# Pooling layers rebuilt in an eight-core decoder trunk: folded weights, running sums on VectorE, a re-ordered first layer and two gate tiles inside the pipelines

## What was changed

In the pooling layers the group weight is first multiplied by `pool_scale`, rounded to bf16 and then multiplied on TensorE with the output weight (`fold`); the product, divided by the window on ScalarE, is written over the output weight's slots. The output projection then acts on window sums minus window times h, which VectorE makes from `hT`: a running sum by `tensor_tensor_scan` for the windows 4, 8 and 16, a difference of neighbours for window 2. The history's sums come from a re-laid input by `tensor_reduce`. The banded matrices and the group tile's slot go. Layer 0 has its own schedule: the first eight `ada` tiles and the fold stand ahead of the pipeline, and blocks enter in steps of their own, with later `x` blocks loaded behind given weight tiles. In all layers a second gate/up tile runs inside the pipeline, and in the gMLP layers `v_mix` of a tile comes one tile later. `sq` has four buffers, not three.

```diff
-    early = [("grp", 0, 0)] + [("ada", 0, t) for t in range(8, 12)] + [("out", 0, t) for t in range(4)]
-    early += [("ada", 0, t) for t in range(12, 20)] + [("gate", 0, 0), ("up", 0, 0)]
-    early += [("ada", 0, t) for t in range(20, 24)]
+    early = [("out", 0, t) for t in range(4)] + [("ada", 0, t) for t in range(8, 20)]
+    early += [("gate", 0, 0), ("up", 0, 0)] + [("ada", 0, t) for t in range(20, 24)]
+    early += [("gate", 0, 1), ("up", 0, 1)]
...
-    def pipeline(stages, i=None, ada_steps=()):
-
-        for step in range(len(order) + len(stages) - 1):
+    def pipeline(stages, at=None, ada_steps=()):
+
+        if at is None:
+            at = lambda k, b: k + order.index(b)
+        last = max(at(k, b) for k in range(len(stages)) for b in order)
+        for step in range(last + 1):
             parts = []
             for k in reversed(range(len(stages))):
-                if 0 <= step - k < len(order):
-                    parts += stages[k](order[step - k])
+                for b in order:
+                    if at(k, b) == step:
+                        parts += stages[k](b)
             if step in ada_steps:
-                parts.append((ada_part(i, 4), 4, 0.1, 1.0))
+                parts.append((ada_part(0, 4), 4, 0.1, 1.0))
             weave(parts)
...
-    def norm_a(key):
-
-        return lambda b: [(squares(key)(b), 8, 0.0, 0.85), (sums(key)(b), 8, 0.12, 0.95)]
+    def norm_a(key, lo=0.0):
+
+        return lambda b: [(squares(key)(b), 8, lo, 0.8), (sums(key)(b), 8, lo + 0.2 * (1.0 - lo), 1.0)]
...
             for oc in range(9):
+                if b == order[0] and oc == 4:
+                    ada_need(i, 2)
                 if oc < 8:
                     p.outproj(i, b, oc)
-                    if b == order[-1] and oc % 2:
+                    if b == order[-1] and i % 2 and oc % 2:
                         free(("out", i, oc // 2))
-                if oc:
+                    if b == order[-1] and i % 2 == 0 and oc == 7:
+                        for t in range(4):
+                            free(("out", i, t))
+                if oc >= 4 and b == order[0] and i == 0:
+                    if oc == 4:
+                        for past in range(3):
+                            p.out_add(i, b, past)
+                    p.out_add(i, b, oc - 1)
+                elif oc and not (b == order[0] and i == 0):
                     p.out_add(i, b, oc - 1)
                 yield
...
+    def fold(i):
+        p.fold_scale(i)
+        for g in range(4):
+            p.fold(i, g)
+            p.fold_copy(i, g)
+            yield
+
     def pool(i):
         def units(b):
             if b == order[0]:
-                load(("grp", i, 0))
-                p.pool_hist(i)
                 p.sample_row(i)
+                p.sample_pool(i)
                 yield
-                p.pool_sample(i)
+            p.pool_diff(i, b, 0)
+            yield
+            for g in range(1, 4):
+                for c in (2 * g, 2 * g + 1):
+                    p.pool_sum(i, b, c)
+                    yield
+                p.pool_diff(i, b, g)
+                if b == order[-1] and g == 3:
+                    p.pool_last(i)
                 yield
-                p.sample_copy(i)
-                yield
...
+        return each(lambda b: 10 + (b == order[0]), 0.0, 0.9)(units)
 
     def v_rows(i):
-        late = []
+        queue = []
 
         def units(b):
             if b == order[0]:
                 for t in range(4):
                     load(("v", i, t))
-            for tt in cfg.parts(b) + [None] * (b == order[-1]):
-                tb = late.pop() if late else None
+            for tt in cfg.parts(b) + [None] * (2 * (b == order[-1])):
+                queue.append(tt)
+                ts = queue[-2] if len(queue) > 1 else None
+                tm = queue[-3] if len(queue) > 2 else None
                 if tt == "s":
                     plan.v_sample(i)
                 elif tt is not None:
                     plan.v(i, tt)
                 if tt is not None:
                     p.v_rows(i, tt)
-                    late.append(tt)
-                else:
+                elif ts is not None:
                     for t in range(4):
                         free(("v", i, t))
-                if tb is not None:
-                    p.v_stats(i, tb)
+                if ts is not None:
+                    p.v_stats(i, ts)
                 yield
-                if tb is not None:
-                    p.v_norm(i, tb)
+                if tm is not None:
+                    p.v_mix(i, tm)
+                if ts is not None:
+                    p.v_norm(i, ts)
                 yield
-                if tb is not None:
-                    p.v_mix(i, tb)
-                yield
-                if tb is not None:
-                    p.v_mixed(i, tb)
-                if tb == 0:
+                if tm is not None:
+                    p.v_mixed(i, tm)
+                if tm == 0:
                     p.v_last(i)
                 yield
-        return each(lambda b: 4 * (tiles(b) + (b == order[-1])))(units)
+        return each(lambda b: 3 * (tiles(b) + 2 * (b == order[-1])))(units)
...
-    def gates(i):
+    def gates(i, t, lo=0.0):
 
         def units(b):
             if b == order[0]:
-                load(("gate", i, 0))
-                load(("up", i, 0))
+                load(("gate", i, t))
+                load(("up", i, t))
             for fc in range(2):
-                p.gate_up(i, 0, 0, fc, b)
+                p.gate_up(i, 0, t, fc, b)
                 yield
-                p.gate_mul(i, 0, 0, fc, b)
+                p.gate_mul(i, 0, t, fc, b)
+                if b == order[-1] and fc:
+                    free(("gate", i, t))
+                    free(("up", i, t))
                 yield
-        return each(4)(units)
+        return lambda b: [(units(b), 4, lo if b == order[0] else 0.0, 1.0)]
 
     def ffn(i):
         for gi, grp in enumerate(cfg.ffn_groups):
             for t in grp:
-                if t:
-                    load(("gate", i, t))
-                    load(("up", i, t))
-                    for fc in range(2):
-                        for b in order:
-                            p.gate_up(i, gi, t, fc, b)
-                            p.gate_mul(i, gi, t, fc, b)
+                if t < 2:
+                    continue
+                load(("gate", i, t))
+                load(("up", i, t))
+                for fc in range(2):
+                    for b in order:
+                        p.gate_up(i, gi, t, fc, b)
+                        p.gate_mul(i, gi, t, fc, b)
                 free(("gate", i, t))
                 free(("up", i, t))
                 ada_ahead(i + 1, 2)
@@ -470,7 +487,7 @@
                 for b in order:
                     for unit in down(i, gi)(b):
                         pass
-                ada_ahead(i + 1, 1)
+                ada_ahead(i + 1, 3)
         return each(9, 0.0, 0.95)(down(i, len(cfg.ffn_groups) - 1))
...
-    p.load_pmat()
     p.condition()
     weave(norm_a((0, 0))(0))
-    ada_pop(4)
-    weave(norm_a((0, 0))(1))
-    ada_pop(4)
     before = later
     for i in range(cfg.DEPTH):
         n1 = [before, norm_a((i, 0)), norm_b(i, 0)]
-        n2 = [outproj(i), norm_a((i, 1)), norm_b(i, 1), gates(i)]
+        n2 = [outproj(i), norm_a((i, 1)), norm_b(i, 1), gates(i, 0), later, gates(i, 1)]
         if i == 0:
             plan.pool(i)
             p.pool_prep(i)
-            pipeline(n1[1:] + [pool(i), later] + n2, i, (3, 4, 5, 6))
+            ada_pop(8)
+            weave(norm_b(0, 0)(0))
+            for unit in fold(0):
+                pass
+            weave(norm_a((0, 0))(1))
+            held = {0: 0, 1: 0, 2: 1, 3: 2, 4: 2}
+            first = {0: lambda b: norm_a((0, 0), 0.6)(b), 1: lambda b: norm_b(0, 0)(b) if b else []}
+            stages = [first[0], first[1], pool(0), outproj(0), norm_a((0, 1)), norm_b(0, 1), gates(0, 0, 0.6),
+                      gates(0, 1)]
+            pipeline(stages, lambda k, b: max(k + b + held[b] - 2, 0), (2, 3, 4))
         elif i % 2 == 0:
             plan.pool(i)
             p.pool_prep(i)
             for t in cfg.ffn_groups[-1]:
                 load(("down", i - 1, t))
-            load(("grp", i, 0))
             for t in range(4):
                 load(("out", i, t))
-            early.extend([("gate", i, 0), ("up", i, 0)])
-            pipeline(n1 + [pool(i)] + n2)
+            early.extend([("gate", i, 0), ("up", i, 0), ("gate", i, 1), ("up", i, 1)])
+            folded = fold(i)
+            once = lambda b: [(folded, 4, 0.0, 1.0)] if b == order[0] else []
+            pool_first = pool(i)
+            pipeline([n1[0], n1[1], lambda b: n1[2](b) + once(b), pool_first] + n2)
         else:
             plan.gmlp(i)
             p.gmlp_prep(i)
@@ -527,7 +551,7 @@
                 load(("v", i, t))
             load(("u", i, 0))
```

(205 more changed lines are left out.)

178 lines of the change are left out of this document (45 added, 133 removed).

## The computation

```python
def _adaln(c, w, b):
    m = jax.nn.silu(c) @ w + b
    return jnp.split(m[:, None, :], 6, axis=-1)

def _pool_mixer(h_ext, valid_ext, w_grp, scale, w_out):
...
    for g, w in enumerate(POOL_WINDOWS):                 # windows 2, 4, 8, 16; 256 channels each
        lo, hi = g * POOL_GROUP, (g + 1) * POOL_GROUP
        s = cs[:, POOL_BUF + 1:, lo:hi] - cs[:, POOL_BUF + 1 - w:L + 1 - w, lo:hi]
        n = cv[:, POOL_BUF + 1:] - cv[:, POOL_BUF + 1 - w:L + 1 - w]
        groups.append(s / n[..., None])
    pooled = jnp.concatenate(groups, axis=-1) - hf[:, POOL_BUF:]
    pooled = pooled.reshape(B, T, len(POOL_WINDOWS), POOL_GROUP)
    mixed = jnp.einsum('btgc,gcd->btgd', pooled, w_grp.astype(jnp.float32))
    mixed = mixed.reshape(B, T, D) * scale.astype(jnp.float32)
    return mixed.astype(h_ext.dtype) @ w_out

def _run_group(...):
...
    for i in range(DEPTH):
        sh1, sc1, g1, sh2, sc2, g2 = _adaln(c, w_ada[i], b_ada[i])
        h = _rmsnorm(x, norm_mix[i]) * (1 + sc1) + sh1
        # layers 0, 2: out = _pool_mixer(...);  layers 1, 3: out = _gmlp_mixer(...)
...
        x = x + g1 * out
        h = _rmsnorm(x, norm_ffn[i]) * (1 + sc2) + sh2
        ff = (jax.nn.silu(h @ ffn_w_gate[i]) * (h @ ffn_w_up[i])) @ ffn_w_down[i]
        x = x + g2 * ff
    return _rmsnorm(x, norm_final), jnp.stack(new_pool), jnp.stack(new_v)
```

## Baseline

| | before |
|---|---|
| median time | 2720.9 us |
| profiled execution, its span | 2715.1 us |
| PE busy | 2533.3 us (93%) |
| DVE busy | 1148.9 us (42%) |
| ACT busy | 750.8 us (28%) |
| chain that ended last | PE 86%, DMA 4%, DVE 4%, ACT 3%, issue 2% |
| spans of the 8 cores | 2709.1 to 2715.1 us, mean granted clock 0.974 to 0.986 |

### One profiled run, no edit

How to read it: one execution, slowest core, us unless ns; L and a number is a source line. 1 busy time by engine, 2 the same in 40 slices (tenths; PEclk the granted TensorE clock), 3 DMA queues, 4 the chain that set the end, 5 groups by cost and what they waited for, 6 DMA issues and landing times.

```text
span 2715.1 us, 45640 instructions; the slowest of 8 cores (2709.1 to 2715.1 us)
## 1 busy us (share of the span) xinstructions
PE 2533.3 (93%) x16644; PEld 1484.3 (55%) x16644; DVE 1148.9 (42%) x2386; ACT 750.8 (28%) x1403; POOL 139.5 (5%) x267
## 2 busy tenths in 40 slices
PE   1678999999899999999999899999998999999997
PEld 0445555555565555655555555555556555555554
DVE  0554242333775523224268424223377552332427
ACT  2436101101541720110146610110154172011014
POOL 1000001000000000000000000100000000000000
PEclk9989999999999999999999899999999999999999
DMA  9663515425013233433511252442401221121203
GB/s 186 138 115 57 84 32 87 77 40 88 8 25 64 46 63 63 71 63 49 84 33 31 53 85 37 81 84 39 81 15 25 47 49 32 32 47 32 42 14 126
DMA packets 52996, 164.38 MB, mean 61 GB/s; under 512 B 4908, under 2 KB 14252, under 8 KB 52748
## 3 DMA queue, kind: packets, MB, share of 16 engines
q0 software_dynamic: 37872, 137.77, 30.7%
q1 hardware_dynamic: 14908, 23.68, 3.0%
HBM read 290.34 MB, written 10.68 MB: 111 GB/s over the span
## 4 chain that ended last, share of the span: by engine, by line
PE 86%; DMA 4%; DVE 4%; ACT 3%; issue 2%; DVEq 0%; ACTq 0%; POOL 0%; SPq 0%; POOLq 0%
PE ps L1017 22%; PE ps L1023 22%; PE ps L1035 21%; PE ps L1007 7%; PE ps L995 4%; PE ps L962 3%; DMA wsl<-t_ada 2%; PE ps L873 2%; DMA arena<-sp 1%; PE ps L861 1%; DVE wk L1355 1%; DVE tmp L1236 1%; PE ps L915 1%; ACT hT L1119 1%; DMA xT<-xt 1%
## 5 line engine op out<-in xcount | busy, mean ns | idle before, releaser
L1017 PE MATMUL ps<-hT,wsl 128*128 128x512 bf16 (+3 forms) x3520 | 702.7, 342 | 13.6 <-ACT hT L1119 13.0
L1023 PE MATMUL ps<-hT,wsl 128*128 128x512 bf16 (+3 forms) x3520 | 694.5, 341 | 0.0
L1396 DVE TENSOR_TENSOR wk<-ps,sq 128x512 bf16<-128x512 f32 (+3 forms) x440 | 258.8, 588 | 969.9 <-PE ps L1023 915.9
L1035 PE MATMUL ps<-wk,wsl 128*128 128x512 bf16 (+3 forms) x3520 | 636.4, 338 | 0.0
L1164 ACT ACTIVATE sq<-ps 128x512 bf16<-128x512 f32 (+3 forms) x440 | 226.4, 514 | 1421.1 <-PE ps L1017 1402.2
L1251 DVE SCALAR_TENSOR_TENSOR xT<-ps,mod,xT 128x512 f32<-128x512 f32 (+2 forms) x640 | 409.7, 641 | 301.4 <-PE ps L1035 225.3
L1017 PEld LDWEIGHTS ps<-hT,wsl 128*128 128x128 bf16 x3520 | 344.9, 99 | 292.2 <-issue 27.5
L1023 PEld LDWEIGHTS ps<-hT,wsl 128*128 128x128 bf16 x3520 | 347.8, 99 | 275.5 <-issue 5.8
L1035 PEld LDWEIGHTS ps<-wk,wsl 128*128 128x128 bf16 x3520 | 343.4, 98 | 267.4 <-issue 1.8
L1007 PE MATMUL ps<-wk,wsl 128*128 128x512 bf16 (+3 forms) x1280 | 250.8, 340 | 1.0 <-DVE wk L1297 1.0
L1092 ACT ACTIVATE sq<-xT 128x512 bf16<-128x512 f32 (+3 forms) x360 | 188.6, 537 | 221.8 <-PE ps L873 137.2
(11 more groups left out here) (77 smaller groups left out, 862.8 us busy)
## 6 DMA issues: line engine op xcount, KB each, us to landing
wsl<-t_ada POOLq DMA_DIRECT2D x96, 512.0 KB, 12.4
wsl<-t_gate POOLq DMA_DIRECT2D x44, 512.0 KB, 7.0
wsl<-t_up POOLq DMA_DIRECT2D x44, 512.0 KB, 9.4
wsl<-t_down POOLq DMA_DIRECT2D x44, 512.0 KB, 9.4
wsl<-t_out POOLq DMA_DIRECT2D x16, 512.0 KB, 10.5
xT<-xt SPq DMA_DIRECT2D x2, 2048.0 KB, 34.1
wsl<-t_v POOLq DMA_DIRECT2D x8, 512.0 KB, 10.8
wsl<-t_u POOLq DMA_DIRECT2D x8, 512.0 KB, 10.3
```

The costliest lines, as they stand in the source:

```text
L1017: ins = pe.matmul(ps[:, pg, 0:n], wcols(("gate", i, t))[:, k, fc * 128:(fc + 1) * 128], hT[:, k, span(b)], start=k == 0, stop=k == 7)
L1023: ins = pe.matmul(ps[:, pu, 0:n], wcols(("up", i, t))[:, k, fc * 128:(fc + 1) * 128], hT[:, k, span(b)], start=k == 0, stop=k == 7)
L1035: ins = pe.matmul(ps[:, p, 0:n], wrows(tile)[:, kk % 2, oc * 128:(oc + 1) * 128], wk[:, kk, span(b)], start=kk == 0, stop=kk == nk - 1)
L1396: dve.tensor_tensor(out=wk[:, wc, span(b)], in0=ps[:, banks.place.get(("up", i, t, fc, b), 0), 0:n], in1=sq[:, sq_ring.place.get(("silu", ...
```

## Expected

TensorE was taken to bound the kernel, busy 2533 of 2715 us. The sum was 2721 - 82 (work) - 30 (layer 0 idle) - 14 (gate tile) = 2595, lowered to 2588 us for layer 0's schedule, between 2545 and 2645.

## Measured

New time over old: 0.992, so faster.

The changed kernel is faster by 0.8%: its time over the time before is 0.992, 95% interval 0.990 to 0.994. The executions take 2697.5 to 2700.9 us, against 2720.8 to 2722.0 us before.

What follows compares the result with a forecast made beforehand.

Steps and rivals of the forecast that it cites:

- Net 80 to 85 us less TensorE work, and most of it should count.: Pooling layers 0 and 2: old products removed, folding matmuls added at 7 us a layer; net 80 to 85 us less work.
- VectorE gains 15 to 20 us a layer and stays just under TensorE.: Pooling pipelines: 45 to 55 us added a layer, 20.5 and 11.0 removed; VectorE, busy 126 of 180 us, stays under TensorE.
- 30 us less idle time in layer 0.: Layer 0's start stays transfer-bound; without banded matrices and old history loads, and two steps shorter, TensorE idles 30 us less.
- The second gate tile and the other fillers bring 12 to 15 us.: Other pipelines: the second gate tile fills gaps, such as 10 us in layer 1, perhaps bringing 12 to 15 us over three layers.
- Two thirds of its idle time lies in layer 0.: TensorE's idle time before: two thirds in layer 0 (82 us in the first 136, 24 next), nearly all the rest in pipelines.
- The way named to the other side: Scans cost twice a plain pass, VectorE limits both pooling pipelines, folded weight delays layer 0: about 2700 us; within 2% given 0.07.

## Afterwards

### Why the prediction was wrong

The prediction was 2588 us (2545 to 2645) and the kernel took about 2699. The direction was right and the size was not: 22 us were gained where 133 were forecast.

**Main cause.** Two losses ate what the change freed. The first is in the feed-forward part, which the prediction put at nothing without a reason. The change also raised `ada_ahead(i + 1, 1)` to `ada_ahead(i + 1, 3)` behind each down group. Three modulation tiles and the gate tile then fill the four slots that the down group leaves free, the up tile is issued only when the down group ends, and TensorE stands 4.4 to 4.9 us, six times, with clock dips behind it. Layers 0, 1 and 2 lose 15.4, 14.4 and 14.2 us, 44 in all. With those tiles spread over the gate tiles, and nothing else changed, the stretches fall by 40 us and the kernel takes about 2660 us, 0.978 of the time before. The waits stay when the second gate tile is taken out of the pipelines, so that tile is not their cause.

The second is in the pooling layers. In layer 2 the limit moved from TensorE to VectorE. With one gate tile in the pipelines, as before, its pipeline takes 284.0 us against 279.9 before the change: 22.5 us less net TensorE work, but 22.9 us more idle time and 10 us more at half clock. With two gate tiles it takes 272.7. When the scans are replaced by plain passes, which leaves the running sums out, it takes 258.8: 13.9 us less time for 14.0 us less VectorE work. For layer 0 this is not shown: with one gate tile its stretch is 358.5 us against 352.3, and without the running sums 336.9 against 339.8 to 346.0.

Step by step:

- **"Net 80 to 85 us less TensorE work, and most of it should count."** The term was mis-sized and the step behind it failed. A line's busy time in the page overlaps with that of other lines, since a matmul's end is modelled beyond the start of the next one, mostly by 144 to 163 ns. The old pooling matmuls add up to 96.6 us over both layers by line, but to 65.2 us when each instant is counted once, and the fold costs 17.7 us. The net is 48 us, and it did not count. In layer 2, with one gate tile, 22.5 us less work met 22.9 us more idle time.
- **"VectorE gains 15 to 20 us a layer and stays just under TensorE."** The work was nearly right. Sums, differences, scaling and history take about 56 us a layer (45 to 55 was said), against some 33 removed. The conclusion failed. It took VectorE's mean, 126 of 180 us busy, as room for more, while in the middle of that stretch, from 1430 to 1500 us, the changed kernel's VectorE is busy 68.5 of 70 us. A scan of 512 columns takes 1.28 us and a plain pass over the same operands 0.68, and each output projection must wait for the last of a serial chain of them.
- **"30 us less idle time in layer 0."** It rose, from 106.2 to 120.1 us. The 30.6 us wait for the history went, and the waits for `ada` tiles fell from 40.0 to 24.9 us. In their place came 43.6 us instead of 20.0 until the first norm, 16.4 us for output weights ahead of the fold and some 23 us for the pooling passes. The `ada` waits that are left lie between 144 and 175 us. Those tiles come late for want of slots: the folded weight keeps four of eight until the last block's projection, from 130 us on the `ada` tiles are issued one at a time as earlier ones are used, and between 88 and 118 us the transfer engines are busy 0.12 of the time. Putting the first block ahead of the modulation tiles brought the first norm from 44 to 17 us and the stretch from 344.0 to 343.2, so the late norm was not what held layer 0. How much a freer slot would bring was not tried.
- **"The second gate tile and the other fillers bring 12 to 15 us."** Far too little. Layers 1 and 3 gained 22.9 and 23.1 us. Taking the second gate tile out costs 14.5, 14.5, 11.3 and 13.7 us in the four pipelines, and putting the token mixing back at its old place costs 5 to 6 us in each gMLP layer. Some 3 us a gMLP layer are left, to which the fourth `sq` buffer may belong; this was not tested. The prediction took 10 us of idle time from one 80 us window of layer 1 as the size of the gaps. Over the three pipelines TensorE stood idle 58.8 us, 22.6 of it in layer 1. It also counted idle time only, while a filled gap keeps the clock up: layer 1's pipeline had 13.7 us at half clock before and 3.4 after.
- **"Two thirds of its idle time lies in layer 0."** 106 of 182 us are 58%, so more was left for the pipelines than this says.
- **The way named to the other side** had VectorE as the limit in both pooling pipelines, all but 20 us eaten, and about 2700 us. VectorE did become the limit in layer 2, and a scan does cost nearly twice a plain pass. But that alone does not give the number, and its agreement is luck: without the feed-forward loss the same kernel is at 2660.

The sum that holds: -8.3 and -7.2 in the pooling layers, -22.9 and -23.1 in the gMLP layers, +44.0 in feed-forward, together -17.5. The last part, the final down group and norm, gave another -1.4, and 19.2 us lie between the two profiled spans.

The scan's price has a page. The Trainium skill, "DVE: opcode table, instruction layouts, handler registers and perf-mode slots", section "Datapath and trigger behaviour", says that the built-in `tensor_tensor_scan` runs at half throughput, because it routes a result back to an earlier stage, which costs bubble cycles for each element. The traces agree with the half: from 256 to 512 columns a scan grows from 746 to 1279 ns, 2.08 ns a column, and the plain pass from 414 to 679 ns, 1.04 ns a column.

### What to carry to other kernels

When a pipeline step is moved from TensorE to VectorE, compare VectorE with its limit in the 50 to 70 us where the step runs, not over the stage, and take a serial chain's end as the time at which the next matmul may start. Read every changed constant of the load order, however small: count the slots that are free while a group holds its own, and list in order what will be loaded into them. When work is removed from TensorE, count each instant once; a line's busy time on the page is an upper bound.

### What the runs showed of the hardware that was not expected

- Short gaps cost more than their length. Six gaps of 4.4 to 4.9 us in the feed-forward stretches (27.8 us) came with 24 us at half clock, which before had been none; that is another 12 us. The share of busy time does not tell the clock: from 68 to 136 us TensorE was busy 40.8 us at a granted clock of 0.77 in the changed kernel, and 42.2 us at 1.00 in the kernel before.
- Small matmuls are cheap where they stand between others. In layer 2 before the change, 120 products of 16 columns and 128 of 128 columns show 171 and 217 ns each in the rows, yet in the timeline a pair of them starts every 80 ns.
